# PEER expert sums on one core: ScalarE makes each diagonal two slots before the sum that uses it

**Profile.** The page is one execution under the profiler, slowest core; times in us unless marked ns, Lnnn a source line. Parts: engine busy times, 40 slices in busy tenths (PEclk is TensorE's granted clock), DMA queues, the critical chain, the costliest instruction groups (busy, mean ns, idle before and its releaser), DMA issues.

```text
span 3957.2 us, 58785 instructions
## 1 busy us (share of the span) xinstructions
PE 3274.1 (83%) x17619; PEld 1713.5 (43%) x17619; DVE 2429.7 (61%) x5758; ACT 800.4 (20%) x1946; POOL 2386.2 (60%) x2152
## 2 busy tenths in 40 slices
PE   5996896688878887888788878987898789888877
PEld 3664565344534453445344534453444344443422
DVE  4563426656765676567656665666566656675684
ACT  1330001122222212211222122212221222121121
POOL 0004401676677667765777577757775777577575
PEclk9998998899999999999999999998999999999999
DMA  3224205999999999999999999999999999999998
GB/s 127 65 78 125 89 16 169 342 372 325 369 386 364 334 361 395 360 339 353 386 368 347 343 386 373 347 331 383 373 350 340 382 372 355 331 363 379 324 339 307
DMA packets 520882, 1231.46 MB, mean 311 GB/s; under 512 B 50258, under 2 KB 246742, under 8 KB 520400
## 3 DMA queue, kind: packets, MB, share of 16 engines
q0 software_dynamic: 301472, 1099.09, 74.5%
q1 hardware_dynamic: 217328, 126.02, 11.1%
q10 hardware_dynamic: 1728, 2.16, 0.2%
HBM read 1203.61 MB, written 23.56 MB: 310 GB/s over the span
## 4 chain that ended last, share of the span: by engine, by line
PE 65%; DVE 9%; issue 8%; ACT 5%; DMA 3%; POOL 1%; DVEq 0%; ACTq 0%; SPq 0%; POOLq 0%
PE ep_ps L1222 41%; PE front_ps L1094 6%; PE front_ps L1160 5%; PE ep_ps L1268 5%; ACT diag L1343 4%; PE front_wide L1142 3%; PE front_wide L1094 3%; DMA rings<-in_peer_v_dram,idx 3%; DVE rings L1598 2%; POOL rings L578 1%; ACT L1355 0%; PE front_wide L1169 0%; DVE rings L1693 0%; PE front_ps L1169 0%; PE front_wide L1236 0%
## 5 line engine op out<-in xcount | busy, mean ns | idle before, releaser
L1222 PE MATMUL ep_ps<-rings,diag 128*128 128x512 f32 x4096 | 2047.6, 629 | 539.2 <-ACT diag L1343 478.1
L578 POOL DMA_INDIRECT rings<-in_peer_u_dram,idx x1024 | 1114.0, 1088 | 821.6 <-DVE hu L1598 290.2
L578 POOL DMA_INDIRECT rings<-in_peer_v_dram,idx x1024 | 1154.3, 1127 | 385.4 <-issue 288.8
L1222 PEld LDWEIGHTS ep_ps<-rings,diag 128*128 128x128 f32 x4096 | 734.5, 195 | 1352.4 <-issue 717.7
L1598 DVE CUSTOM_DVE_ANT_0 rings<-rings,x_rows 128x1024 f32<-128x1024 f32 x1024 | 1243.2, 1218 | 103.3 <-DMA rings<-in_peer_u_dram,idx 72.9
L1343 ACT ACTIVATE diag<-ident,act_v 128x128 f32<-128x128 f32 x1024 | 353.7, 391 | 206.6 <-PE ep_ps L1222 144.5
L1160 PEld LDWEIGHTS front_ps<-h1T,wq_ring 128*128 128x128 f32 x2304 | 285.3, 196 | 58.6 <-issue 58.6
L1160 PE MATMUL front_ps<-h1T,wq_ring 128*128 128x128 f32 (+1 forms) x2304 | 287.4, 277 | 3.8 <-DMA wq_ring<-in_w_q_dram 2.6
L342 PE MATMUL job_ps<-rings,w_ring 128*128 128x352 f32 (+2 forms) x672 | 208.8, 473 | 8.1 <-DMA w_ring<-in_w_in_dram 4.2
L1268 PE MATMUL ep_ps<-rings 128*128 128x352 f32 x576 | 197.1, 481 | 2.0 <-DMA rings<-in_w_in_dram 2.0
L1325 ACT ACTIVATE q_T<-front_ps 128x128 f32<-128x128 f32 (+1 forms) x144 | 38.3, 266 | 717.7 <-PE front_ps L1160 717.7
(11 more groups left out here) (373 smaller groups left out, 2884.2 us busy)
## 6 DMA issues: line engine op xcount, KB each, us to landing
wq_ring<-in_w_q_dram SPq DMA_DIRECT2D x144, 512.0 KB, 11.7
rings<-in_peer_u_dram,idx POOLq DMA_INDIRECT x1024, 6.6
rings<-in_peer_v_dram,idx POOLq DMA_INDIRECT x1024, 6.6
ops<-scratch_operands SPq DMA_DIRECT2D x35, 256.0 KB
w_ring<-in_w_in_dram SPq DMA_DIRECT2D x12, 512.0 KB, 3.9
rings<-in_w_in_dram SPq DMA_DIRECT2D x12, 512.0 KB, 4.6
xrow<-in_x_prompt_dram SPq DMA_DIRECT2D x8, 512.0 KB, 3.7
scratch_h_rows<-xrow POOLq DMA_DIRECT2D x8, 512.0 KB, 2.9
```

The lines of the kernel that those rows point to most:

```text
L578: return pool.indirect_dma_start(out=ring, out_offset=None, in_=table, in_offset=bass.IndirectOffsetOnAxis(ap=index, axis=0))
L1222: mm = pe.matmul(out_ps[:, half, :], diag[:, s % RING, :], v[:, s % RING, half * 512:(half + 1) * 512], start=head == 0 and s == 0, stop=h ...
```

**Old kernel.**

- Median of three runs: 3963.04 us
- The profiled execution: 3959.0 us, span 3957.2 us
- First weighted sum starts: 722.3 us
- The seven periods in the loop: 722.3 us to 3541.5 us; the third ends and the fourth begins at 1931.36 us
- PE busy: 3274.1 us (83%)
- DVE busy: 2429.7 us (61%)
- POOL busy: 2386.2 us (60%)
- ACT busy: 800.4 us (20%)
- Moved by DMA: 1231.46 MB, of which the gathers' queue 1099.09 MB

**Computes.**

```python
sc = jnp.einsum('thpd,hpnd->thpn', q, sub_keys)
s_top, i_top = lax.top_k(sc, PEER_TOPK)
...
best, pos = lax.top_k(cand, PEER_TOPK)
...
hu = jnp.einsum('tkd,td->tk', peer_u[ic], xc)
act = jax.nn.gelu(hu, approximate=False) * gc
return jnp.einsum('tk,tkd->td', act, peer_v[ic])
```

**Patch.** In ACT's `a_turn` the diagonal becomes a function of its slot. Slot 0 makes the diagonals of slots 0 and 1 (`DIAG_LEAD` is 2), and every slot s up to 13 makes that of slot s + 2, ahead of its front work; slots 14 and 15 make none. Each diagonal keeps its own wait for its tile of `diag`. The other engines' programs are the same.

```diff
+        DIAG_LEAD = 2
...
             def a_turn(turn, n, nb, sums=True, dots_left=True, new_block=None):
                 par = n % 2
                 last = n == H - 1 and isinstance(turn, int)
+
+                def diagonal(s):
+                    act.wait_ge(v_used, (turn - 1) * TOPK + s + 1)
+                    act.activation(diag[:, s % RING, :], t.ident[:, :], ACT.Copy, scale=act_v[:, 1 - par, s:s + 1]).then_inc(diag_ready, 1)
+
                 for s in range(TOPK):
                     if sums:
                         if s == 0:
                             act.wait_ge(act_ready, turn)
-                        act.wait_ge(v_used, (turn - 1) * TOPK + s + 1)
-                        act.activation(diag[:, s % RING, :], t.ident[:, :], ACT.Copy, scale=act_v[:, 1 - par, s:s + 1]).then_inc(diag_ready, 1)
+                            for early in range(DIAG_LEAD):
+                                diagonal(early)
+                        if s + DIAG_LEAD < TOPK:
+                            diagonal(s + DIAG_LEAD)
```

**After the run.** Run time went down by 3.1%.

The changed kernel takes **3843.01 us** (median of four runs, 3830.24 to 3849.43), the kernel before 3962.12 beside it (3960.89 to 3966.22): a ratio of 0.9694, 95% interval 0.9668 to 0.972. The forecast was 3795, its range 3710 to 3865. The profiled execution took 3842.6 us, its span is 3840.9 us.

The account below looks back on a forecast made before the run. PE was taken as the pace, waiting for ACT's diagonals. Per period -20.8, 0 and -2 make -22.8; seven periods -160, behind the loop -8, together -168: 3959.0 becomes 3791, median forecast 3795 us, range 3710 to 3865.

Parts of the forecast that it names:

- The mechanism: PE's sums wait 0.77 us for diagonals queued behind ACT's copies; made earlier, they leave waits only at first sums.
- T1 to T4, -20.8: In these turns 30 waits go, -23.1 us a period; 1.5 and 0.8 come back at turn ends.
- some 13 us of delay are absorbed before PE waits: Rings in T1 to T4: eight tiles last 20 to 23 us, landing takes 6.6, so these turns keep their gain.
- POOL's 360 us a period: POOL's busy time plus gather issue per period; POOL and DMA were said to have some 38 to 43 us in hand.
- T5, 0: No gain in T5: its single 0.7 us wait is followed by 6.58 us of waiting for DVE.
- T6 + T7 + T0, -2: PE offers 11.4 us a period in these turns, but row supply limits it: -2, bounds +4 to -11.4.
- Behind the loop, -8: After the seven periods, 18 diagonal waits inside turns make about 12 us; 8 us of gain taken.
- A: Rival: the whole wait comes back, supply follows, turn ends give nothing back; 258 us go, 3705 us; chance 0.16.
- B: Rival: supply limits earlier, at 381 GB/s; T1 to T5 not below 233.1 us, 3889 us; chance 0.14.
- C: Rival: supply already at its ceiling, every 0.77 us returns as a wait for v or u; 3963 us; chance 0.02.
- D: Rival: something else on ACT holds the diagonals, so they come no earlier and the waits stay; 3963 us; chance 0.02.
- E: Rival: rings run dry, PE's clock falls in pauses, each costing 1.8 us; slower, 4103 us at three a turn; chance 0.02.

Follow-up runs that it names:

- Half rows: The changed kernel with gathers of 512 numbers for each token instead of 1024, as many gathers, half the bytes: 3763.0 us, ratio 0.9503.
- half dots: The changed kernel with DVE's dot products over 512 of the 1024 columns, all gathers and sums as before: 3719.5 us, ratio 0.9379.

**Why the prediction was right, and where not.**

It was right on the side and in its range; the forecast itself was 48 us too low. The profiled execution went from 3959.0 to 3842.6, by 116 instead of 168.

- **The mechanism** held. All but two of the 348 waits inside turns are gone, the nine first sums of a period are left (44.0 us against 37.1 in the fourth), one slot of lead is enough, and the two further diagonals at the start of a turn cost nothing that shows.
- **T1 to T4, -20.8:** measured -17.9. T1, T2 and T3 gave 16.1, T4 only 1.8. The step that failed is "some 13 us of delay are absorbed before PE waits", by which these turns were to keep their gain whole: the reserve ended in T4, where PE now waits 2.8 us a period for v rows (mean over the seven; none before). In T1 to T4 together v rows cost 3.7, which the sum put at nothing, and the first sums behind them 2.9, where it had 2.3. I had read POOL's 360 us a period as 43 in hand. Counted by turn as idle time beyond the 0.30 of issue, POOL had 44.6 us before, but 27.8 of them in T6 and T7 and only 11.3 in T2 to T5; after the change T2 to T5 have 0.6, the rest lies in T6 (11.2), T7 (7.2) and T1 (5.0), where it is no use to T4. Half rows showed that it isn't the bytes that hold T4, half dots that DVE's dot products set POOL's pace.
- **T5, 0:** +0.5, right.
- **T6 + T7 + T0, -2:** measured +2.6 (T6 +4.1, T7 -3.6, T0 +2.1), the term that cost most: 7 x 4.6 = 32 of the 52 us. It lies within the bounds of +4 to -11.4, but "T6 some 8 us shorter" was wrong. I let the shortage fall on table rows in T7 and T0, and did not cost the `w_q` loads that share the engines with them. In the changed kernel they were what came last: of PE's waits in the three turns, those for diagonals inside them fell by 11.3 us a period, and 9.2 came for `w_q`, 3.1 at first sums (3.6 at that of T0) and 1.6 for v rows.
- **Behind the loop, -8:** measured -13.4.
- **The rivals.** A: the period is 388, not 368. B: T2 and T3 shrink to PE's length, T1 to T5 take 226.3 us where it had 233.1 as the least, and the stretches reach 394 GB/s; what it had right is that supply already takes back within T1 to T4, by POOL and not by 381 GB/s. C and D: the waits and the time went. E: what it feared is there in small, T6's clock at 0.90 and matmuls of 3.28 instead of 1.95 behind a wait, but at 22 waits for `w_q` in the run, not three a turn.
- The rule of the Trainium skill, "DMA: Bandwidth & Descriptors", section "Where 436 GB/s comes from", that the HBM side binds at about 358 GB/s a core would have meant no gain. The runs do not agree: half dots move 409 GB/s over a whole T3.

Left open: how T6, T7 and T0 divide one supply, and how much of T0's length in the variants is DMA and how much POOL. Two rows speak for DMA: with half rows, and as many gathers, T0 is shortest (40.2), and with half dots, where a gather costs POOL least, it is still 47.0 to 52.6.

**What to carry to other kernels.**

When a wait is taken away, ask of each transfer that shares the DMA engines whether it can still come in time when the others run without a pause; here it was `w_q`, the one with the smallest packets. Count an engine's spare time in the stretch where it is needed, not over the period: POOL had 43 us on paper, 11 of them in T2 to T5, and T1 to T4 were to save 21. And try a change in each stage by itself: here the stage that could not use it gave back 20 us.

**What the runs showed that I had not expected.**

- A gather's time on POOL depends on DVE. One that starts inside a dot product ends 0.82 us after it (1.294 us on average, 0.962 for the others), and v gathers take 995 instead of 1142 ns on average when the dots are half as wide. A DVE instruction of the same length that reads one input from PSUM holds none.
- Beside gathers, the 2.1 MB of `w_q` at the start of T1 take 46 us in packets of 512 bytes, and 23 to 27 in packets of 1024.
- Two halves of a change can be worth less together than one alone: 3843 against 3823 us.
